# Moving the low-part subtractions of the weights from VectorE to GpSimd, with a new order of ScalarE and VectorE work around them

**Profiler page.** The page is one execution under the profiler, slowest core; times in us unless marked ns, Lnnn a source line. Parts: engine busy times, 40 slices in busy tenths (PEclk is TensorE's granted clock), DMA queues, the critical chain, the costliest instruction groups (busy, mean ns, idle before and its releaser), DMA issues.

```text
span 1514.3 us, 25219 instructions
## 1 busy us (share of the span) xinstructions
PE 1345.4 (89%) x8774; PEld 1180.0 (78%) x8774; DVE 988.2 (65%) x2029; ACT 738.8 (49%) x1727; POOL 143.7 (9%) x137
## 2 busy tenths in 40 slices
PE   6898989978997899899889978997899857599997
PEld 3698879967995799689769967996799634388886
DVE  4866758965886688569758875895688616722222
ACT  4635456546735673566456635754573534411110
POOL 3000010001000101000110011000100000212211
PEclk9999989989998999899989989998999879699999
DMA  8221110111021111110110121021102071423440
GB/s 322 70 77 42 31 47 26 45 49 56 15 58 38 54 29 60 51 36 22 61 59 26 28 64 50 22 58 35 56 15 58 20 307 46 154 85 104 125 124 29
DMA packets 95209, 100.59 MB, mean 66 GB/s; under 512 B 4293, under 2 KB 81350, under 8 KB 94058
## 3 DMA queue, kind: packets, MB, share of 16 engines
q1 hardware_dynamic: 92138, 88.38, 18.9%
q0 software_dynamic: 2944, 10.49, 1.8%
HBM read 83.55 MB, written 15.30 MB: 65 GB/s over the span
## 4 chain that ended last, share of the span: by engine, by line
PE 69%; DVE 13%; ACT 7%; issue 6%; DMA 4%; SPq 0%; DVEq 0%; ACTq 0%
PE bank L1069 13%; PE bank L736 12%; PE bank L738 11%; PE bank L737 11%; PE bank L947 3%; DVE arena L1734 2%; DVE arena L1732 2%; DMA w_raw<-w_in 2%; PE bank L868 2%; PE bank L1031 2%; PE bank L1001 2%; PE bank L1039 2%; PE bank L1017 2%; PE bank L1006 2%; PE bank L939 1%
## 5 line engine op out<-in xcount | busy, mean ns | idle before, releaser
L736 PE MATMUL bank<-hT_hi,w_hi 128*128 128x384 f32 (+1 forms) x1224 | 468.7, 383 | 55.2 <-ACT arena L1164 21.6
L738 PE MATMUL bank<-hT_hi,w_lo 128*128 128x384 f32 (+1 forms) x1224 | 428.1, 350 | 13.5 <-issue 13.5
L737 PE MATMUL bank<-hT_lo,w_hi 128*128 128x384 f32 (+1 forms) x1224 | 427.9, 350 | 0.0
L736 PEld LDWEIGHTS bank<-hT_hi,w_hi 128*128 128x128 f32 x1224 | 241.7, 197 | 98.5 <-issue 45.1
L737 PEld LDWEIGHTS bank<-hT_lo,w_hi 128*128 128x128 f32 x1224 | 242.5, 198 | 6.0 <-issue 2.4
L738 PEld LDWEIGHTS bank<-hT_hi,w_lo 128*128 128x128 f32 x1224 | 241.3, 197 | 0.0
L1356 ACT ACTIVATE arena<-bank,arena 128x128 f32<-128x128 f32 x272 | 78.2, 369 | 136.6 <-PE bank L1017 136.6
L1581 DVE SCALAR_TENSOR_TENSOR arena<-arena 128x1154 f32<-128x1154 f32 x96 | 141.0, 1469 | 5.8 <-DVE arena L1581 3.2
L1069 PE MATMUL bank<-wo_hi,ot_hi 128*128 128x512 f32 x288 | 114.4, 397 | 18.3 <-DVE ot_lo L1906 13.4
L1069 PE MATMUL bank<-wo_lo,ot_hi 128*128 128x512 f32 x288 | 113.7, 395 | 0.0
L1069 PE MATMUL bank<-wo_hi,ot_lo 128*128 128x512 f32 x288 | 113.7, 395 | 0.0
(11 more groups left out here) (234 smaller groups left out, 2302.1 us busy)
## 6 DMA issues: line engine op xcount, KB each, us to landing
w_raw<-w_in SPq DMA_DIRECT2D x51, 512.0 KB, 4.0
arena<-scr_G SPq DMA_DIRECT2D x16, 576.0 KB, 4.7
ot<-scr_o SPq DMA_DIRECT2D x9, 1024.0 KB, 6.7
arena<-x_sample SPq DMA_DIRECT2D x16, 512.0 KB, 7.5
arena<-ada_w SPq DMA_DIRECT2D x8, 1024.0 KB, 16.2
wo<-w_out SPq DMA_DIRECT2D x4, 2048.0 KB, 23.0
scr_o<-arena POOLq DMA_DIRECT2D x8, 576.0 KB, 3.1
scr_o<-arena POOLq DMA_DIRECT2D x8, 512.0 KB, 3.0
```

What stands on the lines that cost most here:

```text
L736: pe.matmul(out, w_hi[:, slot, k], hT_hi[:, k, cols], start=first, stop=False)
L737: pe.matmul(out, w_hi[:, slot, k], hT_lo[:, k, cols], start=False, stop=False)
L738: return pe.matmul(out, w_lo[:, slot, k], hT_hi[:, k, cols], start=False, stop=last)
```

**Timings so far.**

- time, median of 3: 1515.95 us (1515.44 to 1516.9)
- the profiled execution: 1515.95 us, span 1514.3 us
- TensorE busy: 1345.4 us (89%)
- VectorE busy: 988.2 us (65%)
- ScalarE busy: 738.8 us (49%)
- GpSimd busy: 143.7 us (9%)
- granted TensorE clock, mean: 0.934
- chain that ended last: TensorE 69%, VectorE 13%, ScalarE 7%, issue 6%, DMA 4%
- w_lo subtraction on VectorE (L1497): 51 times, 1223 ns each, 38.9 us idle before them, 38.1 of it for w_hi

**Reference program.**

```python
h = rmsnorm(x, pre_w) * (1 + scale) + shift
proj = h @ w_in                                  # q, k, v, z, beta, decay, rx, gate
q, k, v = silu(short_conv(qkv))                  # width 4
o_f, s_f = gated_delta_chunked(q, k, v, ...)     # forward, and the same flipped for backward:
#   per chunk: tmat = strict_tril(k beta k^T * decay) + I, solved for u and w, then a scan over chunks
o = rmsnorm(o_f + flip(o_b), norm_w) * silu(z)
xf = short_conv(rx) + conv_b                     # RG-LRU
r, i = sigmoid(xb @ w_r + b_r), sigmoid(xb @ w_i + b_i)
a = exp(-8 * r * softplus(-lam))
y = (linear_scan(a, sqrt(1 - a^2) * i * xf) forward + backward) * silu(gate)
x + gate_mod * rmsnorm(concat(o, y) @ w_out, post_w), final states
```

**Patch.** In the loop over heads, and in the first pass ahead of it from the scores on, the w_lo subtractions go from VectorE to GpSimd, placed between its masks, stores and clears. On ScalarE, the decay exponentials of the scan are spread six to a step over steps 1 to 3, w_hi of the second tile is made in step 4 behind a root, w_hi of the third tile ahead of the silu of kT, the root of the mean of o ahead of the copy of projection 5, and the copy of projection 17 behind the exponential and the square. The first tap of the convolution of v goes from ScalarE to VectorE. On VectorE the RG-LRU gate goes from k = 10 of the inverse loop to ahead of the scores, and gate_o from k = 20 to k = 4.

```diff
--- before.py
+++ after.py
@@ -174,7 +174,7 @@
         Q64 = view("sub", SQ + NCH * BLK, NCH * 64).rearrange("p (c i) -> p c i", i=64)
         sz, sg = view("sz"), view("sg")
         RA, RB, RC, RH = (view("rg", i * TW, TW) for i in range(4))
-        late_rate = view("sub", 0, TW)
+        rates = (RA, view("sub", 0, TW))
         rhs_v, vt, vd, S_new = (view("sub", 2 * SQ + 2 * P * i, 2 * P).rearrange("p (d v) -> p d v", d=2) for i in range(4))
         S = view("sub_tmp").rearrange("p (d v) -> p d v", d=2)
         wg = view("wg").rearrange("p (n j) -> p n j", n=4)
@@ -310,7 +310,6 @@
         rg_out_made = Count(sem("rg_out_made"), 1, 2)
         rg_stored = Count(sem("rg_stored"), 0, 2)
         scored = Count(sem("scored"), 0, 5)
-        v_begun = Count(sem("v_begun"), 0, 1)
         block_copied = Count(sem("block_copied"), 0, 4)
         scores_taken = Count(sem("scores_taken"), 0, 28)
         unblocked = Count(sem("unblocked"), 0, 2)
@@ -616,15 +615,22 @@
                     gp.affine_select(out=rows[:, d], in_=rows[:, d], compare_op=ALU.is_ge, fill=MASKED, base=0,
                                      pattern=[[0, NCH], [s, P]], channel_multiplier=-s).then_inc(masked.sem, 1)
 
+            def low_w(slot, made):
+                gp.wait_ge(w_hi_made.sem, made)
+                gp.tensor_tensor(w_lo[:, slot], w_raw[:, slot], w_hi[:, slot].bitcast(F32), ALU.subtract)\
+                  .then_inc(w_lo_made.sem, 1)
+
             def head_cols(b):
                 head_col("eG", "negeG", b + 1)
                 head_col("gl", "gl", b + 1)
                 gp.tensor_copy(rg_cols, rg_tab[:, :, bd(b + 1, 1)].rearrange("p n a -> p (n a)")).then_inc(head_cols_made.sem, 1)
 
             def phase_a(b):
+                low_w(1, w_lo_made.at(b, 4))
                 gp.wait_ge(scores_taken.sem, scores_taken.next(b, 28))
                 own(gp.tensor_tensor(clear_mark, ident[:, 0:1], ident[:, 0:1], ALU.mult))
                 gp.memset(Zt, 0.0).then_inc(Zt_cleared.sem, 1)
+                low_w(0, w_lo_made.at(b, 5))
 
             def stores(b):
                 gp.wait_ge(S_made.sem, S_made.at(b, 2))
@@ -645,10 +651,14 @@
             masks(-1)
             head_cols(-1)
             phase_a(-1)
+            low_w(1, w_lo_made.at(-1, 6))
             own.clear()
             with gp.Fori(0, HEADS - 1) as h:
+                low_w(0, w_lo_made.at(h, 1))
                 masks(h)
                 stores(h)
+                low_w(1, w_lo_made.at(h, 2))
+                low_w(0, w_lo_made.at(h, 3))
                 gp.wait_ge(stepped.sem, stepped.at(h, 18))
                 gp.wait_ge(S_made.sem, S_made.at(h, 16))
                 gp.wait_ge(qS_taken.sem, qS_taken.at(h, 16))
@@ -657,6 +667,7 @@
                 store_rg(h)
                 phase_a(h)
                 store_oz(h)
+                low_w(1, w_lo_made.at(h, 6))
                 own.clear()
             stores(HEADS - 1)
             store_rg(HEADS - 1)
@@ -1207,6 +1218,16 @@
                 act.activation(to[:, o:o + n], gate_bank(i)[:, 0:n], ACT.Tanh, scale=0.5, bias=bias[:, d:d + 1])\
                    .then_inc(gate_tanh.sem, 1)
 
+            def decay_of_gate(d, b):
+                act.wait_ge(gate_tanh.sem, gate_tanh.at(b, 6 * d + 3))
+                act.activation(RB, RA, ACT.Tanh, scale=nc8_h[:, d:d + 1], bias=nc8_h[:, d:d + 1]).then_inc(rg_t_made.sem, 1)
+                act.wait_ge(rg_t_made.sem, rg_t_made.at(b, 3 * d + 1))
+                act.activation(rates[d], RA, ACT.Exp, scale=c8_h[:, d:d + 1], bias=c8_h[:, d:d + 1]).then_inc(rg_t_made.sem, 1)
+
+            def decay_squared(d, b):
+                act.wait_ge(rg_t_made.sem, rg_t_made.at(b, 3 * d + 2))
+                act.activation(RC, rates[d], ACT.Square).then_inc(rg_t_made.sem, 1)
+
             def gain_root(d, b):
                 act.wait_ge(rg_u_made.sem, rg_u_made.at(b, d + 1))
                 act.activation(RB, RB, ACT.Sqrt, scale=0.25).then_inc(rg_root.sem, 1)
@@ -1241,17 +1262,13 @@
                 act.wait_ge(ss_done.sem, ss_done.next(b, 1))
                 act.activation(hcc["rkinv"], hcc["ssk"], ACT.Sqrt).then_inc(rk_root.sem, 1)
                 if not first:
+                    act.wait_ge(o_meaned.sem, o_meaned.at(b, 1))
+                    act.activation(hcc["rstd"], hcc["rstd"], ACT.Sqrt).then_inc(o_rooted.sem, 1)
                     take_projection(5, b)
-                act.wait_ge(proj_taken.sem, proj_taken.at(b, 6))
-                act.wait_ge(rg_out_made.sem, rg_out_made.at(b, 1))
-                act.activation(v_conv, raw[:, 1, 0:TW], ACT.Copy, scale=convw[:, 0, bd(b + 17, 1)]).then_inc(v_begun.sem, 1)
                 take_projection(6, b)
                 act.wait_ge(scores_taken.sem, scores_taken.next(b, 28))
                 for q in range(4):
                     act.activation(block_in[blk(q), 0:NCH, :], nmat[blk(q), 0:NCH, blk(q)], ACT.Copy).then_inc(block_copied.sem, 1)
-                if not first:
-                    act.wait_ge(o_meaned.sem, o_meaned.at(b, 1))
-                    act.activation(hcc["rstd"], hcc["rstd"], ACT.Sqrt).then_inc(o_rooted.sem, 1)
                 high_w(1, (w_loaded[1].at(b, 2) if not first else 4) * 16)
                 take_projection(7, b)
                 act.wait_ge(conv_done.sem, conv_done.at(b, 4))
@@ -1333,15 +1350,9 @@
                 act.wait_ge(rg_scanned.sem, rg_scanned.at(b, 3))
                 for i in (6, 7, 8):
                     take_gate(i, b)
-                act.wait_ge(gate_tanh.sem, gate_tanh.at(b, 9))
-                act.activation(RB, RA, ACT.Tanh, scale=nc8_h[:, 1:2], bias=nc8_h[:, 1:2]).then_inc(rg_t_made.sem, 1)
+                decay_of_gate(1, b)
+                decay_squared(1, b)
                 take_projection(17, b - 1)
-                act.wait_ge(rg_t_made.sem, rg_t_made.at(b, 4))
-                act.activation(late_rate, RA, ACT.Exp, scale=c8_h[:, 1:2], bias=c8_h[:, 1:2]).then_inc(rg_t_made.sem, 1)
-                act.wait_ge(rg_t_made.sem, rg_t_made.at(b, 5))
-                act.activation(RC, late_rate, ACT.Square).then_inc(rg_t_made.sem, 1)
-
-            DECAYS_TO = (0, 4, 9, 12, 18, 18, 18, 18, 18, 18)
 
             def scan(b, last=False):
                 done = [0, 0]
@@ -1361,13 +1372,13 @@
                         take_gate(10, b)
                     if step == 1:
                         take_gate(11, b)
-                    if not last:
-                        for m in range(DECAYS_TO[step], DECAYS_TO[step + 1]):
+                    if step in (1, 2, 3) and not last:
+                        for m in range(6 * step - 6, 6 * step):
                             exp_decay(m, b)
-                    if step == 2 and not last:
-                        high_w(1, w_loaded[1].at(b, 1) * 16)
                     if step == 4:
                         gain_root(1, b)
+                        if not last:
+                            high_w(1, w_loaded[1].at(b, 1) * 16)
                     done[1] += SCAN_FILLS[step]
                     while 8 * (done[0] + 1) <= done[1]:
                         if not last and done[0] < 4:
@@ -1377,10 +1388,10 @@
                         x = (sz, sg)[step - 5]
                         act.activation(x, x, ACT.Silu).then_inc(silued.sem, 1)
                 if not last:
+                    high_w(0, w_loaded[0].at(b, 2) * 16)
                     act.wait_ge(conv_done.sem, conv_done.at(b, 1))
                     act.wait_ge(KS_done.sem, KS_done.at(b, 16))
                     act.activation(kT, k_conv, ACT.Silu, scale=2.0).then_inc(silued.sem, 1)
-                    high_w(0, w_loaded[0].at(b, 2) * 16)
                     act.wait_ge(conv_done.sem, conv_done.at(b, 2))
                     act.wait_ge(qS_done.sem, qS_done.at(b, 16))
                     act.activation(qT, q_conv, ACT.Silu, scale=2.0).then_inc(silued.sem, 1)
@@ -1640,7 +1651,7 @@
                     way = (lambda a: a[:, P - 1::-1], lambda a: a[:, TW - 1:P + GAP - 1:-1]) if d else \
                         (lambda a: a[:, prompt], lambda a: a[:, sample])
                     for run, first in zip(way, (0.0, colsB[:, bd(B_ST + 8 * d + b, 1)])):
-                        dve.tensor_tensor_scan(run(out), run((RA, late_rate)[d]), run(RB), first, ALU.mult, ALU.add)\
+                        dve.tensor_tensor_scan(run(out), run(rates[d]), run(RB), first, ALU.mult, ALU.add)\
                            .then_inc(rg_scanned.sem, 1)
                     dve.wait_ge(rg_scanned.sem, rg_scanned.at(b, 3 * d + 1))
                     end = 0 if d else P - 1
@@ -1675,8 +1686,8 @@
 
                 if not first:
                     conv(2, xf, b + 1, 2)
-                    low_w(0, w_lo_made.at(b, 3))
                     conv(2, xf, b + 1, 3)
+                    rg_piece("gate", 0, b)
 
                 dve.wait_ge(turn_taken.sem, turn_taken.next(b, 12))
                 own(dve.tensor_scalar(hcc["ssk"], hcc["ssk"], EPS, None, ALU.add))
@@ -1707,10 +1718,9 @@
```

(16 more changed lines are left out.)

**Effect.** New time over old: 1.027, so slower.

The changed kernel takes 1558.05 us (median; 1550.43 to 1562.01) against 1516.34 us of the kernel before on the same chip: a ratio of 1.027, 95% interval 1.023 to 1.031. The profiled execution took 1560.48 us, its span is 1558.9 us.

The account below looks back on a forecast made before the run. TensorE was taken to bound the loop over heads, busy 129.7 of 143 us in one head. Terms of 3.4 + 3.8 + 0.9 - 3.0 - 0.4 = +4.7 us, over 7 heads +33, gave 1548 us, between 1520 and 1572.

Parts of the forecast that it names:

- copy of projection 5 behind the root: ScalarE's copy waits for the root needing mean_o; TensorE needs its bank sooner: 2.1 us a head, 1.3 at low clock.
- w_hi of the scan's second tile later, w_lo by GpSimd: In the scan, w_hi follows step 4's root, GpSimd needs 3.35 us for w_lo: 2.8 us a head and 1 of clock.
- silu of kT behind a w_hi copy: On ScalarE, the w_hi copy ahead of this silu delays kT's transposes by 0.9 us a head.
- new order at the end of the joins: The decay's new order at the end of the joins saves 0.4 us a head.
- wait in front of projection 14 gone, and the start of the next head: Earlier gate_o removes the 2.41 us wait and slow matmuls, -3.8 us; blocks ending near the next head leave some 3.
- The strongest way to the other side: Head-start gaps are VectorE's late blocks and go too: -0.9 us a head, 1510 us; chance of faster 0.15.

**Why the direction was right, and which terms were off.**

The kernel is slower, as forecast: 1558.05 us where 1548 had been expected, 1.027 times the kernel before (1.023 to 1.031). The main cause is one reordering on ScalarE: the square root of the mean of o was put ahead of the copy of projection 5 out of its bank. ScalarE then waits 7.53 us for VectorE's mean, TensorE waits 3.08 us a head for the bank, and the mean granted clock of the stretch is 0.91, where it was 1.00. With that root alone put back the kernel took 1519.78 us against 1518.47 of the kernel before and 1558.05 of the changed one; with that root alone moved in the kernel before it took 1540.96 us, 1.5% more.

Point by point, by one head (a turn of the loop) of 143.71 us before and 148.97 after:

| step of the prediction | forecast, us a head | stretches or waits of the trace |
|---|---|---|
| copy of projection 5 behind the root | +3.4 | +6.1 |
| w_hi of the scan's second tile later, w_lo by GpSimd | +3.8 | +2.4 |
| silu of kT behind a w_hi copy | +0.9 | +1.0 |
| new order at the end of the joins | -0.4 | +0.8 |
| wait in front of projection 14 gone, and the start of the next head | -3.0 | -5.1 |
| sum | +4.7 | +5.3 |

- The root: the mechanism held, the term was too small by almost half. The wait was put at 2.1 us, from the time of VectorE's mean in the kernel before. It is 2.00 us when the root is moved in that kernel, but 3.08 us in the changed one, where a tap of a convolution ahead of the mean took VectorE 3.31 us in place of 1.42 beside a GpSimd subtraction; the forecast had no term for operations that GpSimd holds up. The low clock behind the wait was put at 1.3 us; TensorE's busy time of the stretch grew by 35.44 - 32.38 = 3.06 us.
- The scan's second weight tile: w_lo was expected 2.8 us late, and TensorE waited 2.08. GpSimd needed 2.91 us, not 3.35. The 1 us of low clock that was added to it did not come: the granted clock of the stretch behind is 1.00.
- The silu of kT: 1.00 us waited, 0.9 forecast.
- The end of the joins, where the exponential and the square of the decay were put ahead of the copy of projection 17: the sign was wrong. TensorE's one wait of 3.47 us became 1.81 and 0.91 with three matmuls between, less idling, but the clock of the stretch fell from 0.90 to 0.80, and TensorE's busy time grew by 14.01 - 12.41 = 1.6 us.
- The gain: the 2.41 us wait in front of projection 14 and its slow matmuls went (-4.2 us in that stretch), but not for the reason given. The forecast put it down to gate_o's move from k = 20 to k = 4 of VectorE's inverse loop. With gate_o back at k = 20 that wait stayed away, and it was gone too when only the subtractions and the RG-LRU gate were moved in the kernel before (the longest wait for such a copy was 0.9 us): it is enough that they leave VectorE's loop ahead of gate_o.
- The start of the next head: it was expected that gate_o at k = 4, where VectorE idles 8.45 us, would make its inverted blocks late and give 0.8 us of the gain back. They are late by name, 30.5 us in all, but the gap at a head's start is there without them: with gate_o back at k = 20 the blocks were ready 4.3 us ahead of TensorE's first matmul, TensorE stood still for 31.4 us at the starts of six heads all the same, and the time was 1554.1 us, 1.0231 times the kernel before (1.0172 to 1.0291), within the interval of the changed kernel's ratio. So no cost of the late blocks shows; the stretches at the start of a head became 0.9 us shorter (-3.01 and +2.10).
- The strongest way to the other side named in the prediction was that the two gaps at a head's start, 3.03 and 2.60 us in the kernel before, were VectorE's late blocks and would go. The same run answers it: they stand with the blocks early, and they did not go.

That the sum came so near, 4.7 against 5.3, is in part luck: single terms were off by up to 2.7 us, and the errors partly cancelled. By this head the loop makes 7 x 5.3 = 37 us of the 41.7 between the medians. By the mean of five turns it is 149.9 - 143.4 = 6.5 us a turn, 7 x 6.5 = 45 us, where the two profiled executions differ by 44.5; two of those turns were 3 to 4 us longer than the rest at a lower clock, for which the forecast had no term.

GpSimd itself is not the cause. With the subtractions moved and the RG-LRU gate put earlier as GpSimd's order needs, and nothing else, the kernel took 1489.95 us against 1510.89, a ratio of 0.9852 (0.9811 to 0.9893): VectorE no longer waits for w_hi in its inverse loop, gate_o comes sooner, and the wait behind it falls from 21.6 us to 7.7. With the root and both w_hi copies put back in the changed kernel it took 1497.56 us, 0.9855 of the kernel before. The change thus holds a gain of about 21 us, and three placements that cost some 60 (1558.05 - 1497.56). The Trainium skill, "GPSIMD Engine Reference", section "Engine selection", has GpSimd about half as fast as VectorE at elementwise work with two inputs and advises VectorE; by that the move would cost time. The durations agree (2.78 us against 1.22), the time does not follow: with only the subtractions and that gate moved TensorE waited once for one of them, 3.1 us, while in the kernel before VectorE itself had stood 38.1 us waiting for w_hi.

How much of the root's cost in the changed kernel is due to VectorE being held by GpSimd stays open: the root costs 38 us in the changed kernel and 22.5 in the kernel before, and these differ in more than that.

**What to carry to other kernels.**

On an in-order engine, an instruction with a late input makes everything behind it late: before moving one up, ask what stands behind it and which engine's buffer that frees. A subtraction that is slower on another engine can still make the kernel faster, if it leaves an engine where it waited for its input. And a wait that is long by name may only hide in a gap that stands there anyway: take its cause away before spending effort on it.

**What the runs showed of the hardware that was not expected.**

- A VectorE operation with two SBUF inputs that takes 0.41 us undisturbed took 2.58 us beside a GpSimd subtraction of 2.40; a tap of 1.42 us took 3.31.
- With gate_o back at k = 20 TensorE stands still twice at the start of a turn of the loop, 3.03 and 2.66 us, though VectorE's blocks were there 4.3 us ahead of its first matmul; the profile shows no wait for it, and what makes the gaps is open.
- With two waits of 1.81 and 0.91 us a stretch took 17.31 us, with one of 3.47 it took 16.47: the mean granted clock was 0.80 against 0.90 of full speed. That splitting the wait makes the clock lower was not isolated.
- In the changed kernel two of five turns were 3 to 4 us longer than the others, at a clock of 0.82 in their first half against 0.89 to 0.90. With gate_o alone put back one of five was (152.3 against 147.8 to 148.9 us), and with the root alone moved in the kernel before the turns ran from 144.4 to 151.2 us. With the root alone put back they ran from 142.9 to 143.4. What makes turns uneven is open.
